# Layer 1's modulation between projection and first attention instead of beside the expert choices

### What does this kernel compute?

```python
def hybrid_layer(x, c, pos, state, w_ada, b_ada, norm1_g, norm2_g, w_in, ..., w_out, peer_wq, peer_keys, peer_u, peer_v):
    mod = (jax.nn.silu(c) @ w_ada + b_ada)[:, None, :]      # (.., 1024) @ (1024, 6144)
    sh1, sc1, gt1, sh2, sc2, gt2 = jnp.split(mod, 6, axis=-1)
    h = rms_norm(x, norm1_g) * (1.0 + sc1) + sh1
    qa, ka, va, qb, kb, vb, zb, bb, ab, qc, kc, vc = split_cols(h @ w_in, IN_SPLITS)
    ...                                                     # three token mixers A, B, C
    mixed = jnp.concatenate([o_a, o_b, o_c], axis=-1).astype(x.dtype) @ w_out
    x = x + gt1 * mixed
    h2 = rms_norm(x, norm2_g) * (1.0 + sc2) + sh2
    x = x + gt2 * peer_ffn(h2, peer_wq, peer_keys, peer_u, peer_v)   # top-16 of 16384 experts, 8 heads
    return x, (...)
```

### What does the change do?

`late` now starts after 3 prompt stages (the last is the projection), at 0.202 to 0.358 of the window. Its three weight buffers lie in memory that is idle until the first attention, where the projection's third weight buffer was among others, and it has one PSUM bank, `ps[5]`. The first attention waits for it through the semaphore `modulated`. `rest` is squeezed from 0.012..0.163 to 0.023..0.094. The planned lengths of the stages are set anew. What is computed does not change.

```diff
+        W_3_at = AR.at
         W_3 = AR.room(KD, CW_ + 8)
...
-        rest = spread(LM.modulate(0, [AR.sbuf[:, at:at + SUPER] for at in pairs], spare[0:2], spare[2], spare[3:5], [1, 2], ps[5:6], tells=True), LP, 1, 0.012, 0.163)
-        AR.at = WK
-        late = spread(LM.modulate(1, [AR.room(SUPER) for _ in range(4)], [AR.room(GBLK) for _ in range(2)], AR.room(GBLK),
-                                  [AR.room(GBLK) for _ in range(2)], [0, 1, 2]), LP, 15, 0.907, 0.961)
-        assert AR.at <= arena_cols
+        rest = spread(LM.modulate(0, [AR.sbuf[:, at:at + SUPER] for at in pairs], spare[0:2], spare[2], spare[3:5], [1, 2], ps[5:6], tells=True), LP, 1, 0.023, 0.094)
+        late = spread(LM.modulate(1, [AR.sbuf[:, H2_at:H2_at + SUPER], AR.sbuf[:, SC_at:SC_at + SUPER], AR.sbuf[:, W_3_at:W_3_at + SUPER]],
+                                  spare[0:2], spare[2], spare[3:5], [0, 1, 2], ps[5:6], tells=True), LP, 3, 0.202, 0.358)
...
         of_prompt.insert(3, paced(LP.after_sem(modulated, 1), 1))
-        of_prompt = in_steps_of([13.6, 109.6, 54.5, 1.9, 22.6, 42.8, 48.3, 29.7, 117.2, 33.7, 9.8, 50.9, 20.0, 16.3, 89.0], of_prompt)
-        rest_of_samples = in_steps_of([2.1, 3.2, 244.4, 0.5, 105.2, 57.6, 5.4, 32.5, 12.8, 35.0, 14.4], rest_of_samples)
+        of_prompt.insert(5, paced(LP.after_sem(modulated, 2), 1))
+        of_prompt = in_steps_of([15.6, 109.6, 58.3, 1.7, 53.9, 0.4, 24.9, 51.1, 39.1, 105.0, 32.8, 3.9, 40.8, 8.5, 25.9, 85.0], of_prompt)
+        rest_of_samples = in_steps_of([2.9, 4.6, 244.4, 0.3, 105.2, 103.2, 5.1, 30.1, 16.1, 40.2, 12.4], rest_of_samples)
...
-                          (rest_of_samples, 0.099, 0.952)], [], rest, late)], begin)
+                          (rest_of_samples, 0.102, 1.0)], [], rest, late)], begin)
```

### Where does the old version spend its time?

One profiled execution on the slowest core, in us unless ns is written; L12 is line 12 of the kernel. 1 busy time (PEld: TensorE's weight loads), 2 busy tenths in 40 slices (PEclk: granted clock), 3 DMA queues, 4 the chain that ended last, 5 costly groups with the idle time before them and its releaser, 6 DMA issues. The chain is left out here.

```text
span 4161.8 us, 42838 instructions
## 1 busy us (share of the span) xinstructions
PE 2400.3 (58%) x12622; PEld 1390.6 (33%) x12622; DVE 2509.0 (60%) x5546; ACT 660.6 (16%) x1789; POOL 2284.8 (55%) x2244
## 2 busy tenths in 40 slices
PE   5837778372875564747756549585565225432464
PEld 2624646161434421623443127244431111100220
DVE  1383544768749857692695867708838794557412
ACT  1113111111421111113101011241120100000000
POOL 0274000467676567466765764766557656555465
PEclk7967887696787776868877769797877556565675
DMA  6654155899999989999999999999999989999998
GB/s 253 220 173 132 56 175 206 282 344 334 358 385 351 402 345 405 369 366 391 382 382 350 401 356 389 382 365 359 363 333 386 363 328 352 401 375 407 340 370 258
DMA packets 540048, 1372.47 MB, mean 330 GB/s; under 512 B 67530, under 2 KB 259443, under 8 KB 532476
## 3 DMA queue, kind: packets, MB, share of 16 engines
q0 software_dynamic: 306176, 1107.44, 69.6%
q1 hardware_dynamic: 215212, 245.52, 17.3%
q10 hardware_dynamic: 18432, 16.79, 1.2%
HBM read 1357.79 MB, written 11.95 MB: 329 GB/s over the span
## 5 line engine op out<-in xcount | busy, mean ns | idle before, releaser
L2598 POOL DMA_INDIRECT arena<-in_peer_u_dram,arena x1056 | 1090.4, 1033 | 1037.4 <-DVE arena L2654 452.3
L2598 POOL DMA_INDIRECT arena<-in_peer_v_dram,arena x1056 | 1047.4, 992 | 565.2 <-issue 272.6
L2654 DVE CUSTOM_DVE_ANT_0 arena<-arena,banks 128x1024 f32<-128x1024 f32 x809 | 945.5, 1218 | 63.4 <-DMA arena<-in_peer_u_dram,arena 47.2
L2764 PE MATMUL banks<-arena 128*32 128x512 f32 x4096 | 687.9, 805 | 429.2 <-DMA arena<-in_peer_v_dram,arena 382.4
L2764 PEld LDWEIGHTS banks<-arena 128*32 128x32 f32 x4096 | 146.1, 131 | 870.0 <-issue 865.9
L2654 DVE CUSTOM_DVE_ANT_0 arena<-arena 128x1024 f32<-128x1024 f32 (+1 forms) x247 | 293.5, 1225 | 179.1 <-DMA arena<-in_peer_u_dram,arena 172.9
L842 PE MATMUL banks<-arena 128*128 128x256 f32 (+1 forms) x1024 | 241.6, 398 | 18.9 <-PEq L832 18.9
L842 PEld LDWEIGHTS banks<-arena 128*128 128x128 f32 x1024 | 201.4, 199 | 61.7 <-issue 31.9
L836 PE MATMUL banks<-arena 128*128 128x264 f32 (+1 forms) x768 | 185.2, 403 | 33.9 <-PEq L832 33.9
L2249 POOL DMA_INDIRECT arena<-in_cache_sb_k_dram,arena x64 | 84.1, 1314 | 209.0 <-POOLq L2242 179.6
L1632 PE MATMUL banks<-arena 128*128 128x256 f32 (+1 forms) x640 | 157.1, 407 | 37.2 <-PEq L1630 32.8
(11 more groups left out here) (368 smaller groups left out, 3738.6 us busy)
## 6 DMA issues: line engine op xcount, KB each, us to landing
arena<-in_w_in_dram SPq DMA_DIRECT2D x52, 1024.0 KB, 15.9
arena<-in_w_ada_dram SPq DMA_DIRECT2D x48, 1024.0 KB, 7.8
arena<-in_w_out_dram SPq DMA_DIRECT2D x24, 1024.0 KB, 12.8
arena<-in_peer_wq_dram SPq DMA_DIRECT2D x24, 1024.0 KB, 13.0
arena<-in_peer_u_dram,arena POOLq DMA_INDIRECT x1056
arena<-in_peer_v_dram,arena POOLq DMA_INDIRECT x1056
arena<-in_cache_sb_k_dram SPq DMA_DIRECT2D x128, 128.0 KB
arena<-in_cache_sb_v_dram SPq DMA_DIRECT2D x128, 128.0 KB
```

The lines of the kernel that those rows point to most:

```text
L2598: pool_.indirect_dma_start(G_[g % GR][0:b.parts, :], None, tables[0 if which == "u" else 1], bass.IndirectOffsetOnAxis(ap=rows_of, axis=0) ...
L2654: vec.tensor_tensor_reduce(row, row, h, 1.0, 0.0, ALU.mult, ALU.add, b.AV[0:b.parts, n:n + 1]).then_inc(freed_by_dve, 1)
L2764: last = pe_.matmul(ps[6 + i][j * QUAD:(j + 1) * QUAD, :], DR[:, r % NDR, j, :], G_[b.of_row[4 * r + j] % GR][:, i * GBLK:(i + 1) * GBLK], ...
```

### How long did it take before?

| what | before |
|---|---|
| busy, share of the span | PE 58%, DVE 60%, ACT 16%, POOL 55% |
| first expert gather on POOL (L2598) starts at | 776.44 us |
| projection's last products (L839) end, first attention's score products (L1157) start at | 234 us, 321.69 us |
| PE's waits for weights in the projection, 185 to 320 us | 5.2 us (L664), 2.6 us (L836) |
| share of the DMA engines, 800 to 1600 us | 0.88 to 1.04 |
| `late` weight tiles (L636) issued at | 668.88 to 747.3 us |

### Did it help?

Change in run time: +0.39%.

The changed kernel is slower: 4187.09 us median of 20 runs (4167.65 to 4206.34) against 4174.38 us median of 20 runs (4163.36 to 4184.29) before, a ratio of 1.0039 with the 95% interval 1.0027 to 1.0052. I had forecast 4164 us. The profiled execution took 4190.98 us, its span is 4189.1 us.

A forecast was written before the change was run, and what follows sets the result against it. Expert choices on VectorE and the weight transfer, side by side, set the gathers' start (about 776 us); DMA, mostly 0.9 to 1.0 busy, bounds the rest. Sum: -30 + 16 = -14, about 4164 us, range 4142 to 4186.

The forecast's parts named there:

- The loss ahead of the attention: Between projection and first attention, about 235 to 317 us: the moved 25.2 MB cost nearer 16 us.
- 8 us for an earlier start: At the projection: layer 0's remaining modulation, done sooner, stops disturbing its weights, so layer 1's modulation starts about 8 us earlier.
- the byte term: From 235 to 317 us 17.5 MB fit beside the cache reads; the other 7.7 MB need some 24 us more.
- The gain in the tail: Beside VectorE's choices of experts: taking the modulation out saves 14.5 + 4.8 + 11 = about 30 us.
- The transfer's part: In the tail: VectorE's waits ahead of the modulation's sums, 14.5 + 4.8 us, hold back the choices behind them.
- The rival: Before the first attention: three buffers and cache reads' waits slow the transfer, attention 50 us late, about 4195 us; chance 0.19.
- What the first part loses reaches the end almost whole: From the first gathers, about 776 us, on: DMA mostly 0.9 to 1.0 busy, same bytes, so gains or losses reach the end.

### Why was the prediction wrong?

The cause: layer 1's modulation between projection and first attention costs the part of the kernel ahead of the choices about 46 us, and the tail behind them becomes only 18 us shorter. With that modulation left out (a copy of layer 0's vectors in its place) and all else of the change kept, the first expert gather came at 754.8 us and the kernel took 4157.90 us (ratio 0.9967); with it, 800.9 us and 4187.09 us (1.0039). The tail is the time from the prompt's first choice of experts to the first gather. The ledger to the first gather: the new plan without the modulation brings the prompt's choices 4.0 us forward (668.5 to 664.5), the modulation sets them back by 46.5 (to 711.0), the tail behind them shrinks by 18.0 (107.9 to 89.9); together +24.5 us, from 776.4 to 800.9.

**The loss ahead of the attention, put at 16 us: the step that failed.** The prediction counted bytes: 25.2 MB beside cache reads of 166 to 185 GB/s, 24 us too many, less 8 us for an earlier start. The size of the byte term was about right: with three quarters of the weights not loaded, the attention started 15.1 us and the first gather 15.7 us sooner, which for all of the bytes makes some 21 us (15.7 x 4/3, an estimate that takes the last quarter to be worth as much as each of the others). The DMA engines were indeed full, 0.95 busy at 355 GB/s from 260 to 364 us; but with a quarter of the weights they were only 0.66 busy at 206 GB/s from 260 to 346 us, and the last products still ran at 345 us instead of 363. The 8 us for an earlier start did not come either: TensorE's waits for weights during the projection were 10.0 us instead of 5.2 + 2.6, and the projection ended at 237.2 us, 3.1 us later than before. Left out was everything that is not bytes:

- The start. The projection ends at 237 us, but the first weights are issued at 259.9, because in SyncE's fixed list they stand behind the samples' key reads and small loads. TensorE waits 17.4 us before its first product.
- The turns. Weights go out only between batches of cache reads, and a batch takes SyncE's own time: in the kernel with a quarter of the bytes it loaded eight page numbers and issued eight reads in 8.8 us (306.6 to 315.4) without a wait. Four such batches stand between the first and the last weights, some 35 us (4 x 8.8, an estimate). Between batches SyncE waits for one of the three weight buffers to be free, 37.7 us in 14 waits. With a quarter of the bytes TensorE still waited 41.6 of 56.3 us ahead of these products.
- The end. The last products run at 363 us, the last group is written at 374.6 behind 16 cache reads, the attention starts at 379.4.

How the loss divides among these three is not shown: no run changes the order of SyncE's list, the number of buffers, or what the attention waits for.

Spreading the modulation's steps over too long a stretch of the lists is not the reason: with the steps drawn together and the attention's place moved ahead, the attention still started at 380.1 us and the gather at 814.3. Of the attention's delay of 57.7 us (321.7 to 379.4) the new plan without any modulation makes 20.9 (342.6 us), but it gives this back before the choices; the modulation makes the other 36.8, grows to 46.5 by the choices and gives none of it back.

The Trainium skill, page "HBM Reference", section "Specifications (TRN2)", puts a core that streams alone at about 425 GB/s. The trace agrees: from 280 to 300 us the changed kernel moved 417 GB/s, weights and cache reads together. At 417 GB/s the weights alone are 60 us of transfer, and the 36.9 MB that moved from 260 to 364 us (355 GB/s x 104 us) are 89 us (estimates).

**The gain in the tail, put at 30 us: too high.** The tail became 18.0 us shorter, the new plan's part in it included; no run leaves the modulation out under the old plan. The transfer's part was overrated: with a quarter of the bytes in the kernel before, the first gather came only 9.3 us sooner, and VectorE's waits ahead of the modulation's sums fell from 19.3 to 11.7 us. What was left were in part waits for products on a TensorE that was busy 25.43 of 26 us in that run (690 to 716 us), with the samples' queries and scores and with these products themselves. And a new end appeared: the last of the samples' query products runs at 774.8 us instead of 700.9, and 26 us of scores and samples' choices follow it. The one try to mend this by moving the samples up failed: with their window stage planned earlier the tail fell to 80.7 us, but the prompt's choices came 35.7 us later and the kernel took 4221.94 us.

**The rival was named, at a low chance.** An attention that starts 50 us late and a time of about 4195 us was given as the way to the slower side, at a chance of 0.19, by the ring of three weight buffers and the cache reads' waits in the same list. The attention came 58 us late, the time was 4187. Half of its mechanism is in the trace: SyncE waited 37.7 us for the three weight buffers. The cache reads' waits are not: they were 1.5 us, once, ahead of the first weights; what these reads took from the modulation in that list was SyncE's time for page numbers and issues.

**What the first part loses reaches the end almost whole: borne out in part.** 24.5 us at the first gather became 12.7 us of the median, 16 us by the ratio. Over all seven kernels set against the one before, the time moved the same way as the first gather and by less, from 51 us of the gather at a ratio of 1.0109 (46 us) to 8.8 us at 1.0009 (4 us, within the noise). From the first gather to the end of the span the two traces agree within 3 us (3385.4 before, 3388.2 after), but over the eight traced kernels this stretch runs from 3380.0 to 3396.2 us, so a part of a delay can hide in it. Whether the gathers give some of it back or only vary stays open.

**Move and plan.** With the new plan kept and the modulation put back into the tail the first gather came at 797.3 us (ratio 1.0031), 3.6 us from the changed kernel. Under that plan the modulation costs 42.5 us at the old place and 46.2 at the new one, against 754.8 without it: idle memory and a free bank did not make it cheaper.

### To carry to other kernels

Free DMA share in a stretch is not room for a transfer when its pieces are issued from the same in-order list as other loads: price the start, the turns (the time that the list's own instructions take) and the closing write as well as the bytes. Ask of each wait in front of an instruction whether it is for bytes or for a product; cutting the bytes to a quarter, with all instructions kept, answers it in one run. Before moving work, leave it out at the new place: that gives the most that a better place could win.

### What was not expected of the hardware?

- The first part repeats closely: up to 670 us the starts in the traces of the kernel before and of the same kernel with a quarter of the bytes lie within 2 us of each other, while the 20 runs spread over 21 us before and 39 us after.
- A stretch with the DMA engines 0.95 busy at 383 GB/s (716 to 757 us, before) was bound by them only in part: with a quarter of the modulation's bytes, at 0.26 busy and 79 GB/s in the same stretch, the first gather came just 9.3 us sooner.
- A busy TensorE did not raise its granted clock. From 747 to 775 us of the changed kernel the samples' query products kept it busy 27.31 of 28 us at a granted 0.50, the lower of its two levels (1.2 GHz), after 711 to 747 us with 9.19 of 36 us busy. In the kernel before, the same products ran at 0.50 too (672 to 695 us, 23.00 of 23 us busy), though 640 to 672 us had been busy 24.69 of 32 us at 0.96. The stretches of the changed kernel:

```profile
711.00:747.00 36.00, 9.19 (x45) 4.92 (x43) 31.70 (x166) 5.26 (x10) 0.00 (x0) 0.64 0.43 133
747.00:775.00 28.00, 27.31 (x128) 27.34 (x128) 25.80 (x69) 0.40 (x1) 0.00 (x0) 0.50 0.00 1
```
